# A two-layer hybrid diffusion trunk on eight cores: the projection phase cut into seven stages, with two buffers for the transposed input

**Profiler page.** One profiled execution on the slowest core, in us unless ns is written; L12 is line 12 of the kernel. 1 busy time (PEld: TensorE's weight loads), 2 busy tenths in 40 slices (PEclk: granted clock), 3 DMA queues, 4 the chain that ended last, 5 costly groups with the idle time before them and its releaser, 6 DMA issues.

```text
span 1831.8 us, 23418 instructions; the slowest of 8 cores (1821.0 to 1831.8 us)
## 1 busy us (share of the span) xinstructions
PE 998.4 (55%) x7805; PEld 549.5 (30%) x7864; DVE 632.0 (34%) x1703; ACT 593.8 (32%) x948; POOL 463.1 (25%) x378
## 2 busy tenths in 40 slices
PE   0155256876478735654636345464655454445785
PEld 0133233443234423322313123232323222233442
DVE  0033441124521124344253433444445423442122
ACT  0221125662266732212131213312222131224763
POOL 2346451012510112121212321111111134453001
PEclk9977677588777867666757667585757577677757
DMA  8935101000000032030303262000000010010000
GB/s 189 157 29 67 31 13 47 1 1 1 1 24 1 1 102 34 15 38 15 29 18 29 44 108 54 9 32 21 21 21 21 21 27 7 5 32 24 13 13 24
DMA packets 70436, 61.35 MB, mean 33 GB/s; under 512 B 44208, under 2 KB 56240, under 8 KB 70320
## 3 DMA queue, kind: packets, MB, share of 16 engines
q0 software_dynamic: 51744, 30.15, 13.2%
q1 hardware_dynamic: 17424, 25.51, 4.1%
q10 hardware_dynamic: 1152, 4.19, 0.7%
HBM read 77.41 MB, written 12.58 MB: 49 GB/s over the span
## 4 chain that ended last, share of the span: by engine, by line
PE 39%; ACT 17%; issue 13%; DVE 13%; POOL 11%; DMA 5%; DVEq 1%; ACTq 0%; POOLq 0%
PE PS L463 14%; ACT sb_PT L645 11%; PE PS L735 7%; POOL sb_rq L516 4%; POOL sb_S L576 3%; PE PS L652 3%; DMA sb_ring<-w_mod 3%; PE PS L634 2%; POOL sb_qkb L582 2%; PE PS L454 2%; PE PS L640 2%; PE PS L660 2%; ACT sb_S L509 2%; DMA sb_win<-w_in 1%; PE PS L728 1%
## 5 line engine op out<-in xcount | busy, mean ns | idle before, releaser
L645 ACT ACTIVATE sb_PT<-PS 128x1024 bf16<-128x1024 f32 x352 | 351.0, 1022 | 162.2 <-PE PS L634 135.6
L463 PE MATMUL PS<-sb_win,sb_hT 128*128 128x256 bf16 (+1 forms) x1477 | 303.4, 363 | 22.5 <-DVE sb_hT L457 21.7
L516 POOL TENSOR_TENSOR sb_rq<-sb_ssq,sb_cm 128x26 f32<-128x26 f32 x36 | 162.1, 4504 | 307.4 <-DVE sb_ssq L514 253.0
L463 PEld LDWEIGHTS PS<-sb_win,sb_hT 128*128 128x128 bf16 x1504 | 153.6, 103 | 168.1 <-issue 92.1
L454 PE MATMUL PS<-sb_identf_s,sb_S 128*128 128x128 f32 x288 | 63.4, 394 | 188.5 <-ACT sb_S L450 178.2
L493 ACT ACTIVATE sb_thb<-PS 128x256 bf16<-128x256 f32 (+1 forms) x84 | 35.9, 456 | 376.4 <-PE PS L463 247.0
L735 PE MATMUL PS<-sb_wout,sb_mixT 128*128 128x512 bf16 x422 | 131.9, 481 | 26.2 <-DVE sb_mixT L730 24.4
L713 POOL TENSOR_TENSOR sb_ssb<-sb_ssb,sb_cm 128x4 f32<-128x4 f32 x28 | 28.4, 1015 | 421.4 <-DVE sb_ssb L711 421.3
L457 DVE TENSOR_SCALAR sb_hT<-PS,sb_gsT,sb_modT 128x128 bf16<-128x128 f32 x288 | 95.0, 402 | 56.9 <-PE PS L454 56.9
L588 PE MATMUL PS<-sb_identb_s,sb_qkb 128*128 128x128 bf16 x112 | 15.4, 286 | 175.8 <-DVE sb_qkb L545 100.2
L454 PEld LDWEIGHTS PS<-sb_identf_s,sb_S 128*128 128x128 f32 x288 | 51.2, 206 | 197.2 <-issue 197.2
(11 more groups left out here) (136 smaller groups left out, 1460.4 us busy)
## 6 DMA issues: line engine op xcount, KB each, us to landing
sb_ring<-w_mod POOLq DMA_DIRECT2D x48, 256.0 KB, 5.8
sb_win<-w_in POOLq DMA_DIRECT2D x32, 352.0 KB, 17.0
sb_ring<-dfts SPq DMA_DIRECT2D x24, 256.0 KB, 3.5
sb_xs<-xs ACTq DMA_DIRECT2D x8, 512.0 KB, 11.9
sb_wout<-w_out POOLq DMA_DIRECT2D x16, 256.0 KB, 9.3
sb_arena<-xp SPq DMA_DIRECT2D x8, 512.0 KB, 3.2
nb<-sb_S SPq DMA_DIRECT2D x16, 256.0 KB, 2.0
yp<-sb_arena SPq DMA_DIRECT2D x8, 512.0 KB, 2.6
```

Of the source, the lines that this page charges most:

```text
L463: P.op("pe", lambda e, k=k: e.matmul(out=bank(b, oc0, n), lhsT=hT[:, k, :], rhs=win[:, k, c0:c0 + n], start=(k == 0), stop=(k == 7)), read ...
L516: P.op("pool", lambda e: e.tensor_tensor(out=rq[:, 0:26], in0=ssq[:, 0:26], in1=cm05[:, 0:26], op=POWOP), reads=[R("ssq_" + sg_[0]) for sg ...
L645: P.op("act", lambda e: e.activation(out=pt, in_=PS[:, b0 * 512:b0 * 512 + 1024], func=AF.Exp), reads=[RB[b0], RB[b0 + 1]], writes=[ptr])
```

**Timings so far.**

| what | value |
|---|---|
| time, median of 3 | 1834.17 us (1833.64 to 1834.57) |
| profiled execution, its own time | 1833.51 us |
| its span (slowest of 8 cores) | 1831.8 us (cores 1821.0 to 1831.8) |
| granted TensorE clock, mean by core | 0.726 to 0.737 of full |
| TensorE matmuls busy | 998.4 us, 55% |
| VectorE busy | 632.0 us, 34% |
| ScalarE busy | 593.8 us, 32% |
| GpSimd busy | 463.1 us, 25% |
| share of the chain that ended last | TensorE 39%, ScalarE 17%, issue 13%, VectorE 13%, GpSimd 11%, DMA 5% |

**Reference program.**

```python
def mixer_layer(x, shift, scale, gate, ...):
    h = rms_norm(x, norm_g) * (1.0 + scale) + shift
    qa, ka, va, ga, qb, kb, vb, gb, uc, gc = split_columns(h @ w_in)   # 1024 -> 2816 columns
    qa = rms_norm(qa.reshape(b, s, 8, 64), qn_a);  ka = rms_norm(ka.reshape(b, s, 2, 64), kn_a)
    qb = rms_norm(qb.reshape(b, s, 4, 2, 32), qn_b); kb = rms_norm(kb.reshape(b, s, 4, 2, 32), kn_b)
    if ctx_a is None:                       # prompt: k and v are outputs too
        new_a, new_b = stack([ka, va]), stack([kb, vb])
    else:                                   # latent: 2-D rotary, then the cached context is appended
        qa, ka, qb, kb = rope_2d(...)
        ka_all, va_all, kb_all, vb_all = concatenate([own, cached])
    oa = gqa_attention(qa, ka_all, va_all)
    ob = rms_norm(diff_attention(qb, kb_all, vb_all, lam), subln_g) * (1.0 - lam_init)
    oc = fourier_mix(uc, w_c)               # real part of a 2-D DFT, then a linear map
    mix = concatenate([oa * silu(ga), ob * silu(gb), oc * silu(gc)])
    return x + gate * (mix @ w_out), new_a, new_b
```

**Modification.** The transposed input `hT` gets a second buffer, chosen by the parity of the tile. `phase1` returns seven parts: F (scale, transpose), X and Y (two halves of the projection), Bx (sums of squares and the power), By (gates and the values of mixer B), B2a (normalise, rotate, and the prompt's stores) and B2b (transposes of queries and keys). The instructions and their sizes are the same. `run_p1` issues them in another order, and the hook runs at the end of a tile's turn instead of behind its projection.

```diff
-        hT = sb("hT", [128, 8, 128], BF16)
+        hT2 = sb("hT", [128, 2, 8, 128], BF16)
...
-        def phase1(l, cond, xt, xres, si, mode, dst, ropev=None, outs=None):
+        def phase1(l, cond, xt, xres, si, mode, dst, ropev=None, outs=None, par=0):
...
-            def fa():
+            hTv = hT2[:, par, :, :]
+            HTp = HT2[par]
+
+            def fF():
                 xn = S3[:, 0:1024]
                 P.op("act", lambda e: e.activation(out=xn, in_=xt, func=AF.Identity, scale=rstdx[:, si:si + 1]),
...
+            def fX():
                 if want_q:
                     proj(2, 0, 512)
-                    proj(4, 768, 512)
-                    proj(7, 2560, 256)
-                if mode == "full":
+                if want_k:
                     proj(3, 512, 256)
-                    proj(5, 1280, 512)
-                    proj(6, 1792, 512)
...
+                if mode == "full":
+                    proj(5, 1280, 512)
+                elif mode == "kvu":
+                    proj(5, 1536, 256, 256)
+                else:
+                    proj(5, 1280, 256)
+
+            def fY():
                 if want_q:
...
+                    proj(4, 768, 512)
+                    proj(7, 2560, 256)
+                if mode == "full":
+                    proj(6, 1792, 512)
+                elif mode == "kvu":
+                    proj(6, 1792, 256)
+                else:
+                    proj(6, 2048, 256, 256)
+
+            def fBx():
                 if want_k:
                     P.op("act", lambda e: e.copy(out=dst["va"][:, :, 0:64], in_=bank(3, 128, 128).rearrange("p (g d) -> p g d", g=2)),
...
-            def fb2():
+            def fBy():
+                if want_q:
+                    sg = SG[:, dst["sg"], :]
...
+            def fB2a():
                 if want_k:
                     for ch in range(2):
                         P.op("pe", lambda e, ch=ch: e.matmul(out=bank(0, ch * 256, 256), lhsT=UT[:, ch * 128:(ch + 1) * 128], rhs=bcs[:], start=True, stop=True),
...
+            def fB2b():
                 tb = bank_bf(1)
                 tb7 = bank_bf(7, 512, 512)
...
-            return (fa, fb1, fb2)
+
+            return dict(F=fF, X=fX, Y=fY, Bx=fBx, By=fBy, B2a=fB2a, B2b=fB2b)
...
         def run_p1(tiles, after_a=None):
-            n = len(tiles)
-            tiles[0][0]()
-            if after_a:
-                after_a(0)
-            tiles[0][1]()
-            for i in range(1, n):
-                tiles[i][0]()
-                if after_a:
-                    after_a(i)
-                tiles[i - 1][2]()
-                tiles[i][1]()
-            tiles[n - 1][2]()
+            T = tiles
+            n = len(T)
+            hook = after_a if after_a else (lambda i: None)
+            T[0]["F"]()
+            T[0]["X"]()
+            if n > 1:
+                T[1]["F"]()
+            T[0]["Y"]()
+            T[0]["Bx"]()
+            hook(0)
+            for t in range(1, n):
+                T[t]["X"]()
+                T[t - 1]["By"]()
+                T[t - 1]["B2a"]()
+                if t + 1 < n:
+                    T[t + 1]["F"]()
+                T[t]["Y"]()
+                T[t]["Bx"]()
+                T[t - 1]["B2b"]()
+                hook(t)
+            T[n - 1]["By"]()
+            T[n - 1]["B2a"]()
+            T[n - 1]["B2b"]()
```

More of the change, by code:

```diff
@@ L288, in build_program @@
         SGR = [R("sg%d" % t) for t in range(4)]
-        HT = [R("hT%d" % c) for c in range(8)]
+        HT2 = [[R("hT%d_%d" % (p_, c)) for c in range(8)] for p_ in range(2)]
         WIN = [[R("win%d_%d" % (k, h)) for h in range(2)] for k in range(8)]
@@ L456, in fa, with proj @@
                 for c in range(8):
-                    P.op("dve", lambda e, c=c: e.tensor_scalar(out=hT[:, c, :], in0=tpx[:, c, :], scalar1=gsT[:, l, c, cond:cond + 1],
+                    P.op("dve", lambda e, c=c: e.tensor_scalar(out=hTv[:, c, :], in0=tpx[:, c, :], scalar1=gsT[:, l, c, cond:cond + 1],
                                                                scalar2=modT[:, l, c, cond:cond + 1], op0=ALU.mult, op1=ALU.add),
[L459 to L464, removed]
+                         reads=[RB[c // 4], R("gsT%d" % l), R("modT%d" % l)], writes=[HTp[c]])
+            def proj(b, c0, n, oc0=0):
+                for k in range(8):
+                    P.op("pe", lambda e, k=k: e.matmul(out=bank(b, oc0, n), lhsT=hTv[:, k, :], rhs=win[:, k, c0:c0 + n], start=(k == 0), stop=(k == 7)),
+                         reads=[HTp[k]] + WIN[k], writes=[RB[b]], sig=(k == 7))
+            def fX():
                 if want_q:
                     proj(2, 0, 512)
-                    proj(4, 768, 512)
-                    proj(7, 2560, 256)
-                if mode == "full":
+                if want_k:
                     proj(3, 512, 256)
-                    proj(5, 1280, 512)
-                    proj(6, 1792, 512)
[L474 to L480, removed]
                 if want_k:
@@ L484, in fa @@
                             P.op("pe", lambda e, ch=ch, k=k: e.matmul(out=bank(3, 256 + ch * 128, 128), lhsT=win[:, k, 2304 + ch * 128:2304 + (ch + 1) * 128],
-                                                                      rhs=hT[:, k, :], start=(k == 0), stop=(k == 7)),
-                                 reads=[HT[k]] + WIN[k], writes=[RB[3]], sig=(k == 7))
-            def fb1():
-                if want_q:
[L490 to L497, removed]
+                                                                      rhs=hTv[:, k, :], start=(k == 0), stop=(k == 7)),
+                                 reads=[HTp[k]] + WIN[k], writes=[RB[3]], sig=(k == 7))
+                if mode == "full":
[5 more added lines that the diff above has]
+            def fY():
+                if want_q:
+                    proj(4, 768, 512)
[7 more added lines that the diff above has]
+            def fBx():
                 if want_k:
@@ L500, in fb1 @@
                          reads=[RB[3]], writes=[dst["va_r"]])
-                    P.op("act", lambda e: e.copy(out=dst["vb"][:, :, 0:64], in_=bank(6, 0, 256).rearrange("p (g d) -> p g d", g=4)),
-                         reads=[RB[6]], writes=[dst["vb_r"]])
                     if outs is not None:
                         P.op("act", lambda e: e.copy(out=ostage[:, 128:256], in_=bank(3, 128, 128)), reads=[RB[3]], writes=[R("ost_VA")])
-                        P.op("act", lambda e: e.copy(out=ostage[:, 512:768], in_=bank(6, 0, 256)), reads=[RB[6]], writes=[R("ost_VB")])
                     P.op("dve", lambda e: e.tensor_copy(out=UT[:], in_=bank(3, 256, 256)), reads=[RB[3]], writes=[R("UT")])
@@ L517, in fb1 @@
                      reads=[R("ssq_" + sg_[0]) for sg_ in segs] + [R("cm05")], writes=[R("rq")])
-            def fb2():
+            def fBy():
+                if want_q:
+                    sg = SG[:, dst["sg"], :]
+                    sgr = SGR[dst["sg"]]
+                    for (b, c0, n, o) in ((4, 0, 512, 0), (6, 256, 256, 512), (7, 0, 256, 768)):
+                        P.op("act", lambda e, b=b, c0=c0, n=n, o=o: e.activation(out=thb[:, o:o + n], in_=bank(b, c0, n), func=AF.Tanh, scale=0.5),
+                             reads=[RB[b]], writes=[R("thb%d" % o)])
+                        P.op("dve", lambda e, b=b, c0=c0, n=n, o=o: e.scalar_tensor_tensor(out=sg[:, o:o + n], in0=thb[:, o:o + n], scalar=1.0, in1=bank(b, c0, n),
+                                                                                           op0=ALU.add, op1=ALU.mult),
+                             reads=[R("thb%d" % o), RB[b]], writes=[R("sg%d_%d" % (dst["sg"], o))])
+                if want_k:
+                    P.op("act", lambda e: e.copy(out=dst["vb"][:, :, 0:64], in_=bank(6, 0, 256).rearrange("p (g d) -> p g d", g=4)),
+                         reads=[RB[6]], writes=[dst["vb_r"]])
+                    if outs is not None:
+                        P.op("act", lambda e: e.copy(out=ostage[:, 512:768], in_=bank(6, 0, 256)), reads=[RB[6]], writes=[R("ost_VB")])
+            def fB2a():
                 if want_k:
@@ L583, in fb2 @@
                                  reads=[R("S1_" + nm), R("S4_%s0" % ty), R("S4_%s1" % ty)] + OST, writes=[R("qkb_" + nm)])
+                if outs is not None and want_k:
+                    na_ap, nb_ap = outs
+                    P.dma("sp", lambda e: e.dma_start(out=na_ap, in_=ostage[:, 0:256]), reads=[R("ost_KA"), R("ost_VA")], writes=[R("o_na")])
+                    P.dma("sp", lambda e: e.dma_start(out=nb_ap, in_=ostage[:, 256:768]), reads=[R("ost_KB"), R("ost_VB")], writes=[R("o_nb")])
+            def fB2b():
                 tb = bank_bf(1)
@@ L858, in sample_layer, with b2a_ @@
                 half, tt = t // 4, t % 4
-                fa, fb1, fb2 = phase1(l, 1, xs[:, t, :], XS[t], t, "full" if half == 0 else "kvu", sample_dst(t, tt if half == 0 else None), ropev=rope[:, tt, :])
```

(10 more changed lines are left out.)

**Estimate beforehand.** No engine but the loop from one GpSimd power to the next through VectorE, GpSimd, TensorE and ScalarE was the bound. Gains of 72, 28, 12 and 6 us sum to 118 (1716 us); less 16, 1732 us, range 1695 to 1792.

**After the run.** The changed kernel takes 1723.99 us (median of 8 runs, 1722.58 to 1730.93) against 1834.62 us for the kernel before (1833.64 to 1835.7): ratio 0.94, 95% interval 0.9389 to 0.9412, about 110 us faster. 1732 us had been predicted.

The account below looks back on a forecast made before the run.

Parts of the forecast that it names:

- The prompt: Prompt pairs: first power used at once while TensorE projects the second tile, postponed tail taking part back; about 72 us gained.
- Per sequence with a tail: Prompt: 10 us net gained for each of six sequences with a postponed attention tail, 6 us for the two without.
- The layer with streamed modulation weights: Layer streaming modulation weights in the same hooks: loads and their small matmuls come later, so some 16 us taken off.
- the eight intervals behind tiles with queries and keys: Latent tiles with queries: 3 to 4 us gained for each of 8 tiles, cache loads coming into the open; 28 us.
- the six between tiles with keys alone: Latent tiles with keys alone: 2 us of the 3.6 us before the next power go, for 6 tiles 12 us.
- The query-only tiles of layer 0: The later query tiles were to give another 6 us.
- the query and key transposes and their copies: Latent tiles with queries: with the gate products these fill 6.7 us from rotary to next power; they leave, about 2 stay.
- The way to a slower kernel: Cache loads (about 9 us) bare in 8 loops, tail eating the prompt's whole gain: 1888 us; slower given 0.09.
- The sum: Whole kernel: gains of 118 us give 1716 us; with some 16 us taken off, 1732 us.

**Why the prediction was right, and where its terms were off.**

**The main cause.** The gain comes from the order in which a tile's parts are issued to engines that each work through a list in order, not from the hook's place and not from the second buffer. (A tile's parts lead up to one power -0.5 on GpSimd, 4.5 us, which its normalising waits for. The hook is the set of loads, or of postponed work, issued once per tile.) With the old order of the parts (the gates alone stood elsewhere) and the hook late, the kernel took 1847.8 us, slower than the 1834.6 before. With the new order and the hook put back ahead of the preceding tile's normalising it took 1701.7 us, and with the new order, a single buffer and the next tile's transposes behind the sums 1697.1 us, both faster than the changed kernel's 1724.0. (The Trainium skill, "PSUM — Partial Sum Buffer", section "Engine vs sequencer instructions", says that the queues of ScalarE, VectorE and GpSimd are strictly first in, first out. The trace agrees: in the kernel before VectorE used a finished power 16 us late, behind the tail, the postponed end of the preceding attention, in its list.)

**The prompt.** The prediction said that the first power of a prompt pair (a sequence's two tiles) would be used at once, while TensorE projects the second tile, and that the tail of the preceding attention, moved behind the second power, would take part of this back: 72 us in all. The mechanism held. In the last prompt layer the two powers came 12.9 us apart instead of 33.3, the way from the second power to the Fourier grew from 8.9 to 23.9 us, and the two prompt layers fell by 81 us on core 6. Per sequence with a tail the estimate was 10 us. Layer 1 gave 6.2 to 8.4, and for its first sequence 9.5 where 6 had been written; layer 0 gave 8 to 15, and 12 for its first.

**The layer with streamed modulation weights.** The prediction took 16 us off because the weight loads and their small matmuls, issued by the hook, would come later. This step was wrong in sign: that prompt layer gained 50 us and the other 31. Their coming later cost nothing: with the new order and the hook put back early this layer took 383.2 us, against 381.9 with the hook late. In the kernel before, its powers lay 43 to 48 us apart and not 33, because these matmuls stand behind the second tile's projection on TensorE and the tail's VectorE work stands behind them. A pair of that layer, in the kernel before:

```profile
784.70 4.51 POOL L516 TENSOR_TENSOR sb_rq<-sb_ssq,sb_cm 128x26 f32<-128x26 f32 x1 [5.16 <-DVE sb_ssq L514]
...
798.10 0.22 DVE L371 TENSOR_SCALAR sb_modT<-PS,sb_bmodT_s 128x2 f32<-128x2 f32 x1 [9.49 <-PE PS L369]
...
815.73 3.70 DVE L528 TENSOR_TENSOR sb_S<-sb_S,sb_rq 128x512 f32<-128x512 f32 x4
...
828.62 4.49 POOL L516 TENSOR_TENSOR sb_rq<-sb_ssq,sb_cm 128x26 f32<-128x26 f32 x1 [10.01 <-DVE sb_ssq L514]
```

VectorE stood idle 9.49 us for the first of these matmuls (L369) with the whole tail still to do, and used the power that ended at 789.21 only at 815.73. Afterwards these powers lay 17.6 us apart against 12.9 in the other layer, so this layer had more to gain.

**The latent tiles.** For the eight intervals behind tiles with queries and keys the prediction had 28 us, and for the six between tiles with keys alone 12. Both terms were too large: of the 33 us that the latent projections gained, the eight gave 12.5 and the six 3.6. The steps between two cached tiles did fall as written, by 3.4 to 4.1 us in layer 1 and by 3.6, 4.3 and 0.3 in layer 0. But the hook at the end of the turn puts a fourth cache load into a loop, that of the first tile with keys alone, which became longer in both layers: 25.3 to 26.7 us in layer 0, 19.8 to 25.5 in layer 1. With the hook put back the step of layer 1 was 16.6 us. Of the six, the last interval of each layer fell by 1.8 us, nearly the 2 that had been written. The other four gave nothing together, since the hook's other work (the matmuls that build the gate) moved on by one interval: 18.4 and 12.5 us became 12.4 and 17.0 in layer 1. What the prediction did not have is that the two layers' first powers came 4.6 and 3.6 us sooner behind the input norm's power, 8.3 us in all, since its sums no longer stand behind the whole projection (with the projection in one piece this gain was gone). The query-only tiles of layer 0 gave 8.6 us where 6 had been written.

**What carries the latent gain.** The prediction named the query and key transposes and their copies, which leave the loop from one power to the next. Put back ahead of the next tile's sums, they made it 1763.5 us, and the latent projections lost all they had gained. It did not name the cutting of the projection into two halves, which is needed as well. With the projection in one piece the kernel took 1796.9 us, so the order without the split gives about 39 us of the 110 and the latent projections again gain nothing: the next tile's transposes wait behind the second half on TensorE, and the sums behind those transposes' copies on VectorE.

**The way to a slower kernel.** The prediction's strongest way there was that each cache load, about 9 us from the power's end to its landing, would stand bare in eight loops and that the tail would eat the prompt's whole gain. It was half there. The loads did come into the open, with TensorE idle for 10.8 us until they landed (5.6 with the hook early), but 6.9 us after the power's end and not 9; the rows that the prediction names show a load's issue and not its landing. With the hook put back early the latent projections were 24 us shorter, so its late place cost a part of the gain and not more than the gain. The tail took back 15 of the 20 us by which a pair's powers came closer.

**The sum** came within 8 us (1732 against 1724), and that closeness is luck, because errors of opposite sign met: the prompt was set 9 us too low, the latent tiles with keys 16 us too high, and 16 us were taken off for a cost that the runs do not show.

**What to carry to other kernels.**

Where every engine works through its list in order, a software pipeline is made by the order in which the parts are issued: put the part that starts the longest chain (here the sums before a 4.5 us power) ahead of everything that only drains the preceding tile, and split a part whose second half nobody on the chain needs. Ask of a second buffer where its early copies come to stand in another engine's list: here a single one, with the copies behind the sums, did better (1697.1 us against 1724.0), though that run changed the buffer and the copies' place together. Work that waits for a load belongs in the list behind other work of the same engine that does not wait: TensorE stood idle 10.8 us for cached keys, and 5.6 with half a projection ahead of them.

**What the runs showed that was not expected.**

- The prompt's value copy (L505) has to wait until the preceding tile's store from the same staging tile has landed. In layer 1 the store, issued at 1134.34, lets the copy run 1.8 us later, at 1136.14. In layer 0, where three loads of modulation weights have just been issued (L362), it takes 6.5 us, and there the two powers of a pair lie 17.6 us apart. With the hook early the last such loads had been issued 20 us before the same store, and the copy ran 1.8 us behind the store (760.43 and 762.22); so the loads are the likely cause, but no run changed them alone. In the changed kernel:

```profile
748.26 4.49 POOL L516 TENSOR_TENSOR sb_rq<-sb_ssq,sb_cm 128x26 f32<-128x26 f32 x1 [14.97 <-DVE sb_modT L371]
...
752.71 2.71 POOL L362 DMA_DIRECT2D sb_ring<-w_mod  x3
...
755.60 0.33 SPq L601 DMA_DIRECT2D na<-sb_S  x1
...
762.06 0.27 ACT L505 COPY sb_S<-PS 128x128 f32<-128x128 f32 x1 [6.17 <-DMA na<-sb_S]
...
765.86 4.50 POOL L516 TENSOR_TENSOR sb_rq<-sb_ssq,sb_cm 128x26 f32<-128x26 f32 x1 [10.44 <-DVE sb_ssq L514]
```

- In layer 1 the tail's last product got slower by its move: its 15 recorded matmuls took 5.87 us at a granted clock of 0.57, after TensorE had waited 6.7 us ahead of the tail's transposes and 1.3 us behind them. Before, in the same layer, they took 3.40 us at a clock of 1.00, soon after a projection (row below). In layer 0 they were slow before as well, 5.88 us at 0.57 behind a wait of 6.3 us. So in layer 1 it ran mostly at the lower of its two levels, 1.2 GHz, where it had run at 2.4. (The Trainium skill, "TensorE: Matmul & The Clock Gate", section "What's actually happening", says that the throttled state is the default and that activity releases it; these rows agree.)

```profile
1223.70 3.40 PE L735 MATMUL PS<-sb_wout,sb_mixT 128*128 128x512 bf16 x15 [1.16 <-DVE sb_mixT L730]
```
